# Layer norms reordered: the loads of k and v ahead of the caches, their splits between the chunks of x, the alpha product one chunk ahead, GpSimd's bias pass behind the chunks

## The diff under test

On the sync queue the five loads of the caches move from behind the last `mem` block to behind the first xp block, so k, v and xp 0 are issued ahead of them. ScalarE squares the mean straight from the bank, ahead of copying it, and takes one piece of memory work at a time between the chunks: k's split ahead of chunk 0, v's ahead of chunk 1, the memory values and the two xp blocks ahead of chunk 6 (before: k and v ahead of chunk 0, the rest ahead of chunk 4). VectorE's product with alpha for chunk m + 1 comes at the end of chunk m, one of its weight remainders moves behind the last residual and one behind the reciprocal, and k and v are split behind chunks 1 and 2 instead of both behind chunk 4. GpSimd's bias pass waits for all 8 chunks.

```diff
@@ sync
-                if key[0] == "mem" and key[2] == 3:
+                if key[0] == "xp" and key[2] == 0:
                     l = key[1]
                     sp.wait_ge(blk_done, AT["d", 2 * l, KC - 1, 2] + 1)
                     sp.dma_start(kcs[:, 0:WIN], kcs_d[l]).then_inc(cache_in, 16)
...
@@ gpsimd, finish_x
+                pool.wait_ge(x_lo, (e + 1) * KC)
                 for c in range(KC):
-                    pool.wait_ge(x_lo, e * KC + c + 1)
@@ scalar, norm
+                nc.scalar.activation(mean_sq[:, 0:n], bank[2][:, 0:n], ACT.Square).then_inc(mean_sq_ready, 1)
                 nc.scalar.activation(mean[:, 0:n], bank[2][:, 0:n], ACT.Copy).then_inc(mean_ready, 1)
                 act.drain().then_inc(bank_free[2], 1)
-                nc.scalar.activation(mean_sq[:, 0:n], mean[:, 0:n], ACT.Square).then_inc(mean_sq_ready, 1)
...
-                ahead = AT[("mem", l, 1) if which == 0 else ("wo", l, KC - 1) if which == 1 else ("d", 2 * l + 1, KC - 1, 2)]
+                ahead = AT[("mem", l, 0) if which == 0 else ("wo", l, KC - 1) if which == 1 else ("d", 2 * l + 1, KC - 1, 2)]
                 if which == 0:
                     take_mem(l, 0)
-                    take_mem(l, 1)
                 prep_after(ahead)
                 for c in range(KC):
-                    if which == 0 and c == KC // 2:
+                    if which == 0 and c == 1:
+                        take_mem(l, 1)
+                        prep_after(AT["mem", l, 1])
+                    if which == 0 and c == KC - 2:
                         take_mem(l, 2)
                         take_mem(l, 3)
                         prep_after(AT["mem", l, 3])
@@ vector
+            def less_pilot(l, which, m):
+                i, off, n = ln_cols(l, which)
+                dve.wait_ge(pilot_ready, i + 1)
+                nc.vector.scalar_tensor_tensor(out=x[:, m, off:T], in0=x[:, m, off:T], scalar=ALPHA, in1=pilot[:, 0:n],
+                                               op0=ALU.mult, op1=ALU.subtract)
@@ vector, residual
-                    dve.wait_ge(pilot_ready, i + 1)
-                    nc.vector.scalar_tensor_tensor(out=xm, in0=xm, scalar=ALPHA, in1=pilot[:, 0:n], op0=ALU.mult, op1=ALU.subtract)
+                    if m == SHIFTED:
+                        less_pilot(l, which, m)
                     dve.drain()
                     dve.wait_ge(blk_done, done + 1)
...
+                if SHIFTED <= m < KC - 1:
+                    less_pilot(l, which, m + 1)
@@ vector, ffn
-                    prep_after(AT["d", fb, m, 1])
+                    if m < KC - 1:
+                        prep_after(AT["d", fb, m, 1])
@@ vector, norm
-                prep_after(AT[(("d", 2 * l, KC - 1, 2), ("wo", l, KC - 2), ("d", 2 * l + 1, KC - 1, 1))[which]])
+                prep_after(AT[(("d", 2 * l, KC - 1, 1), ("wo", l, KC - 2), ("d", 2 * l + 1, KC - 1, 1))[which]])
...
                 nc.vector.reciprocal(rstd[:, 0:n], rstd[:, 0:n])
                 dve.drain()
+                if which == 0:
+                    prep_after(AT["d", 2 * l, KC - 1, 2])
...
-                    if which == 0 and c == KC // 2:
-                        prep_after(AT["mem", l, 1])
+                    if which == 0 and c in (1, 2):
+                        prep_after(AT["mem", l, c - 1])
```

## What the kernel has to compute

```python
def _layer(x, ...):
    x = _layer_norm(ALPHA * x + 0.5 * _swiglu(x, ffn1_w_gate, ffn1_w_up, ffn1_w_down), ln1_g, ln1_b)
    h = x @ w_in                       # xp | q | k | v | xq | gates
    ...                                # pooling, sliding-window and cross attention
    x = _layer_norm(ALPHA * x + merged @ w_o, ln2_g, ln2_b)
    x = _layer_norm(ALPHA * x + 0.5 * _swiglu(x, ffn2_w_gate, ffn2_w_up, ffn2_w_down), ln3_g, ln3_b)

def _layer_norm(x, g, b):
    mu = jnp.mean(xf, axis=-1, keepdims=True)
    var = jnp.mean(jnp.square(xf - mu), axis=-1, keepdims=True)
    return (xf - mu) * lax.rsqrt(var + LN_EPS) * g + b

mk = mem_prompt @ w_mem_k[l]; mv = mem_prompt @ w_mem_v[l]     # for the cross attention
```

## Baseline

| | |
|---|---|
| time, median of 3 runs (lowest to highest) | 1035.57 us (1034.77 to 1036.31) |
| the profiled execution: its time, its span | 1034.01 us, 1032.3 us |
| TensorE (PE) busy | 955.2 us, 93% |
| VectorE (DVE) busy | 707.6 us, 69% |
| ScalarE (ACT) busy | 570.6 us, 55% |
| GpSimd (POOL) busy | 105.2 us, 10% |
| mean granted TensorE clock, per core | 0.968 to 0.971 of full speed |
| span of the cores | 1028.6 to 1032.3 us |

### Its profile

One profiled execution on the slowest core, in us unless ns is written; L12 is line 12 of the kernel. 1 busy time (PEld: TensorE's weight loads), 2 busy tenths in 40 slices (PEclk: granted clock), 3 DMA queues, 4 the chain that ended last, 5 costly groups with the idle time before them and its releaser, 6 DMA issues.

```text
span 1032.3 us, 20433 instructions; the slowest of 8 cores (1028.6 to 1032.3 us)
## 1 busy us (share of the span) xinstructions
PE 955.2 (93%) x6702; PEld 926.6 (90%) x6702; DVE 707.6 (69%) x1084; ACT 570.6 (55%) x993; POOL 105.2 (10%) x136
## 2 busy tenths in 40 slices
PE   6999999999799999879999979999998999569996
PEld 6999999999688999779999969999997889559995
DVE  4544444446787668877777687777776977678875
ACT  5443434233556674556566546656545667467775
POOL 0000000023440000240000140000034400000000
PEclk9999999999899999989999989999998999889998
DMA  9955544542665457537778756777838899869993
GB/s 273 313 146 150 147 143 134 147 138 51 220 186 165 137 144 191 173 113 222 220 224 234 215 158 189 232 221 215 238 118 246 231 267 205 269 184 319 330 314 114
DMA packets 61046, 204.78 MB, mean 198 GB/s; under 512 B 9552, under 2 KB 9936, under 8 KB 60544
## 3 DMA queue, kind: packets, MB, share of 16 engines
q1 hardware_dynamic: 60944, 203.48, 66.6%
HBM read 201.78 MB, written 1.80 MB: 197 GB/s over the span
## 4 chain that ended last, share of the span: by engine, by line
PE 77%; DVE 6%; DMA 5%; issue 4%; DVEq 3%; ACT 3%; SPq 1%; ACTq 0%
PE psum L1391 26%; PE psum L1381 12%; PE psum L1382 11%; PE psum L1383 11%; PE psum L1393 11%; DMA raw<-in_w 5%; DVE wl L908 2%; ACT wh L528 2%; PE psum L1390 1%; PE psum L1720 1%; DVEq L912 1%; DMA out_ks<-kcs 1%; PE psum L1705 1%; DVEq L924 1%; PE psum L1672 1%
## 5 line engine op out<-in xcount | busy, mean ns | idle before, releaser
L908 DVE TENSOR_TENSOR wl<-raw,wh 128x1024 fp32r<-128x1024 f32 (+2 forms) x380 | 456.5, 1210 | 182.1 <-ACT wh L528 177.1
L528 ACT ACTIVATE wh<-raw 128x1024 fp32r<-128x1024 f32 (+2 forms) x380 | 390.4, 1035 | 159.7 <-PE psum L1383 85.9
L1391 PE MATMUL psum<-xs,wh 128*128 128x400 f32 (+3 forms) x1040 | 313.4, 369 | 16.7 <-DVE xs L1135 9.8
L1393 PE MATMUL psum<-xs,wl 128*128 128x200 f32 (+3 forms) x910 | 232.6, 256 | 0.0
L1391 PEld LDWEIGHTS psum<-xs,wh 128*128 128x128 f32 x1040 | 192.2, 192 | 23.8 <-issue 23.3
L1393 PEld LDWEIGHTS psum<-xs,wl 128*128 128x128 f32 x910 | 176.8, 194 | 0.1
L1381 PE MATMUL psum<-xs,wh 128*128 128x326 f32 x368 | 117.4, 319 | 16.5 <-DVE xs L1345 9.4
L1382 PE MATMUL psum<-xs,wh 128*128 128x326 f32 x368 | 117.0, 318 | 0.0
L1383 PE MATMUL psum<-xs,wl 128*128 128x326 f32 x368 | 116.3, 316 | 0.0
L1391 PE MATMUL psum<-hs,wh 128*128 128x400 f32 x352 | 104.0, 366 | 0.0
L1381 PEld LDWEIGHTS psum<-xs,wh 128*128 128x128 f32 x368 | 70.8, 192 | 17.7 <-issue 17.7
(11 more groups left out here) (227 smaller groups left out, 1552.7 us busy)
## 6 DMA issues: line engine op xcount, KB each, us to landing
raw<-in_w SPq DMA_DIRECT2D x347, 512.0 KB, 4.8
raw<-in_w SPq DMA_DIRECT2D x32, 384.0 KB, 4.4
cst<-in_cst SPq DMA_DIRECT2D x1, 1363.0 KB, 19.6
x<-in_x SPq DMA_DIRECT2D x4, 326.0 KB, 7.1
norm_rows<-in_rows SPq DMA_DIRECT2D x2, 576.0 KB
mem<-in_mem SPq DMA_DIRECT2D x1, 1024.0 KB, 16.3
raw<-in_w SPq DMA_DIRECT2D x2, 256.0 KB, 4.8
mks<-in_mks SPq DMA_DIRECT2D x2, 256.0 KB, 3.8
```

The source lines that it names most:

```text
L528: nc.scalar.activation(wh[:, slot(b), first:cols], raw[:, b % NR, first:cols], ACT.Copy).then_inc(w_hi, 1)
L908: nc.vector.tensor_tensor(wl[:, slot(b), part], raw[:, b % NR, part], wh[:, slot(b), part].bitcast(F32), ALU.subtract).then_inc(w_lo, 1)
L1391: out = nc.tensor.matmul(both, w[0], v, start=first, stop=last)
L1393: out = nc.tensor.matmul(bank[b][:, 0:n], w[1], v[:, 0, :], start=False, stop=False)
```

## Expected

TensorE (93% busy) was taken to set the pace, standing still at each layer's first norm. Savings of 7 + 5 + 1.6 = 13.6 us, less perhaps 2 given back in the mixing, gave 1024 us, range 1018.5 to 1030.5.

## On the chip

New time over old: 0.9898, so faster.

The changed kernel takes 1025.94 us (median, 1024.1 us at the lowest) against 1035.18 us before, measured beside it. The ratio is 0.9898, with a 95% interval of 0.9883 to 0.9913: 10.6 us less. Of the profiled executions, the slowest core went from 1032.3 to 1022.4 us.

A forecast was written before the change was run, and what follows sets the result against it.

The forecast's parts named there:

- Where the gain lies: First norm of each layer: k and v end 7 us earlier in layer 0, 5 us in layer 1.
- Why k and v came late: Layer 0's first norm: caches issued ahead of k delay it to 253.1, its load takes 8.8 us, TensorE waits until 271.9.
- How the terms add: Whole kernel: savings of 7, 5 and 1.6 us sum to 13.6, with perhaps 2 given back.
- Chunk 0: Layer 0's first norm: ScalarE rounds chunk 0 near 259 us, as k, v and xp 0 land before the norm.
- The remainders of the chunks: Layer 0's first norm: each comes about 0.35 us faster without the bias pass, the last at 272 instead of 276.
- The other two norms: Behind attention and the second FFN: alpha product (0.36) and square (0.45) leave the chain, some 0.8 us each.
- What the mixing gives back: Start of the mixing: VectorE, now close behind TensorE, gives back perhaps 2 us.
- The road to a slower kernel: Both layers: delayed bias pass slows VectorE and pool sums, late xp 1 stalls ScalarE: 1039 us; slower by over 0.2%: 0.03.

## Afterwards

### Why the prediction was right, and where its steps missed

The prediction was 1024 us, with 13.6 us won and 2 given back. Measured were 1025.94 us and a ratio to before of 0.9898 (0.9883 to 0.9913), 10.6 us.

The main cause of the measured gain: at the first norm of each layer TensorE no longer stands still for k and v. Before, it waited 6.5 us at one stretch in layer 0 for their split weights, and the granted clock was 0.60 in the idle stretch and 0.75 in the 9 us of products behind it. After, its longest wait there is 1.9 us, and the clock is 1.00 while most of these products run. From the first cache load to the end of the products of k and v it took 30.15 us before and 24.55 after in layer 0, 25.65 and 19.2 in layer 1 (medians of the 8 cores): 12.05 us, of which the stages behind gave back 3.05. The two other norms won 2.35. An estimate for the clock's part in layer 0: some 12 products fewer ran at the lower level, where they come every 0.27 us instead of every 0.15, about 1.4 us; TensorE's waits fell from 7.0 to 3.1 us (1.9 + 1.2).

Step by step:

- *Where the gain lies.* The prediction put 7 us in layer 0's first norm and 5 in layer 1's. Measured 5.6 and 6.45: the sum of 12 was right because two errors of 1.4 us cancelled, which is luck.
- *Why k and v came late.* The prediction blamed the queue, with the caches ahead of k, and took the 8.79 us load on the path for k's. That is the step that failed. The load was v's (k's took 7.1 us), and the late landing cost time because ScalarE wanted both k and v before it rounded chunk 0. Moving the caches alone, with nothing else of the change, gave 1032.35 us, 3.2 us of the 10.6. With the caches put back into the changed kernel it took 1027.68 us: 0.1 us lost in layer 0 (24.65 against 24.55) and 3.15 in layer 1, so in layer 1 the queue does matter, where chunk 0 can be rounded 7.4 us behind the cache load and k landed only at 8.1 to 10.4. In layer 0 either part cures the wait, loading earlier or wanting only k first. With both undone the kernel took 1028.86 us, its ratio to before rose from 0.9898 to 0.9949, and layer 0's norm took 23.8 to 29.1 us from core to core, with v's landing, against 24.1 to 24.8. About half of the gain hangs on this pair. The other half stays without it. It belongs to the bias pass and the statistics together, which the prediction saw as small terms; how it divides between them isn't shown, as neither, put back alone, changed the whole time by more than the intervals show, and v also landed sooner on some cores of that run than before.
- *How the terms add.* They don't. Layer 0's 5.6 us are 2.7 for the load order and 2.9 for the rest if the load order is changed first, while it is worth 0.1 and the rest 5.5 if it is changed last. The prediction gave each part a saving of its own.
- *Chunk 0.* It was expected rounded at 259 on the clock of the profile before; it came 9.85 us behind the first cache load, 260.2 on that clock. VectorE's weight remainder, moved behind the reciprocal, took 1.90 us instead of 1.23 while GpSimd took off the mean. With the statistics and this remainder put back as before, chunk 0 came 8.6 us behind the cache load and layer 0's norm was 1.05 us shorter than in the changed kernel.
- *The remainders of the chunks.* Expected 0.35 us faster each with GpSimd's bias pass behind the chunks; they came every 0.94 us instead of every 1.41, and took 0.55 where one under the pass took 1.03. Yet the norm as a whole was only 0.95 us longer in layer 0 with that pass put back into the chunks. The last pair started 21.7 us behind the cache load, where the last remainder was forecast to end by then. ScalarE's block ahead of chunk 6 held it: VectorE idled 2.39 us there.
- *The other two norms.* Expected 0.8 us each, from the product with alpha (0.36) and the square of the mean (0.45, from the start of the mean's copy to that of the square; the square itself took 0.37). Measured 2.35 in sum. With the statistics as before 2.65 came back, so the mechanism was right and its size too small; with the bias pass put back alone 1.15 came back, a term that the prediction didn't count in these two norms.
- *What the mixing gives back.* Expected 2, from VectorE close behind TensorE; measured 1.55 + 1.5. In layer 0 the bias pass is most of it: put back into the chunks, it made the norm 0.95 us longer and the stage behind 1.2 us shorter. The 9.03 us of GpSimd passes now lie over the rotation of k (0.82 for 0.49 us, 0.69 for 0.16). The whole kernel took 1026.24 us with that pass in the chunks, no difference that its interval shows. In layer 1 the pass isn't the cause (the stage took 76.55 us with it in the chunks, 76.4 without), and what costs 1.5 us there stays open.
- *The road to a slower kernel* (the delayed bias pass holding VectorE and GpSimd's sums of the pool branch, and ScalarE stalled by a late xp block) opened only by the 1.2 us above. GpSimd idled 4.11 us between its bias pass and the sums of the pool branch, so they weren't held by it, and the two xp weights were rounded at 272.14 us without a wait for their loads.

On the contention, the Trainium skill ("SBUF — State Buffer", Who interferes with whom) states that a VectorE instruction with two inputs in SBUF contends with a GpSimd instruction that reads SBUF, and that the one that comes second is blocked rather than slowed. The trace agrees that both kinds are hit, the chunk remainders (0.55 to 1.02 us) and the weight remainders (1.23 to 1.90 us), and that the reciprocal, which has one input, takes 2.19 us before and after with GpSimd at work beside it. Which one is blocked shows where single operations of the bias pass are read (VectorE's weight remainder and GpSimd's first operation; GpSimd's fourth, with VectorE idle; VectorE's copy of 8 columns and the GpSimd operation under way):

```profile
275.83 1.22 DVE L910 TENSOR_TENSOR wl<-raw,wh 128x1024 fp32r<-128x1024 f32 x1
275.88 1.75 POOL L479 TENSOR_TENSOR x<-x,par 128x326 f32<-128x326 f32 x1 [11.36 <-DVE xs L1149]
...
280.93 0.72 POOL L479 TENSOR_TENSOR x<-x,par 128x326 f32<-128x326 f32 x1
...
283.94 0.97 POOL L479 TENSOR_TENSOR x<-x,par 128x326 f32<-128x326 f32 x1
284.25 0.69 DVE L1190 TENSOR_TENSOR kcs<-rope_tmp,rope_in 128x8 f32<-128x8 f32 x1
```

GpSimd's operation, 0.05 us behind VectorE's, takes 1.75 instead of 0.72 us while VectorE's keeps its 1.22, and the copy of 8 columns ends at 284.94, with the GpSimd operation that it met (284.91). That agrees: the one that comes second waits.

Left open: why v landed in time on two cores in the run with caches and splits as before (8.4 and 8.8 us behind the first cache load), and on none in the profile before (10.5 to 12.2). No run varied what the cores load at the same time.

### What to carry to other kernels

Where an engine does prefetched work ahead of the work on the path, ask what each piece needs and not only how long it takes: one load waited for in the wrong place cost two layers some 5 us here, and in layer 0 it could be cured at the load or at the waiting engine. Price the parts of such a change in both orders, alone and as the last one left out, since cures of one wait don't add. And follow work that is moved out of a contended stretch to where it lands: GpSimd's pass took 0.95 us out of the norm and put 1.2 into the stage behind it.

### What the runs showed of the hardware

- What a VectorE operation loses to one of GpSimd doesn't grow with its length in these rows, so a short one suffers most: the rotation's copy of 8 columns took 0.69 us under the bias pass and 0.16 without, the chunk remainder of 326 columns 1.02 and 0.55, a pair of weight remainders of 1024 columns 2.89 and 2.35. GpSimd pays too: one of its operations took 0.72 us alone and up to 1.75 behind a weight remainder.
- Loads of one size, issued at the same distance behind the same event, land at different times on different cores: with the caches ahead, v landed 8.4 to 12.6 us behind the first cache load over the 8 cores of one execution, and layer 0's norm that waits for it took 23.8 to 29.1 us. With the wait gone, all cores of the changed kernel took 19.2 us in layer 1, to the tenth.
- After 6.5 us without work the products of k and v came 0.27 us apart (272.54, 272.81, 273.08), at the lower level. Without the long wait they came 0.15 us apart (275.64, 275.79, 275.94), at the upper one, up to a fall of the clock for the last 7 of the 48 (276.52, 276.79, 277.06).
